# Hybrid decoder layer with a mixture of experts: gates and initial rows are formed tile by tile inside the output projection

**Trace summary.** How to read it: one execution, slowest core, us unless ns; L and a number is a source line. 1 busy time by engine, 2 the same in 40 slices (tenths; PEclk the granted TensorE clock), 3 DMA queues, 4 the chain that set the end, 5 groups by cost and what they waited for, 6 DMA issues and landing times.

```text
span 2161.1 us, 35581 instructions
## 1 busy us (share of the span) xinstructions
PE 2080.2 (96%) x11530; PEld 1681.5 (78%) x11531; DVE 1477.3 (68%) x2291; ACT 1192.9 (55%) x1651; POOL 212.2 (10%) x201
## 2 busy tenths in 40 slices
PE   6999989988999999999999999999999999999997
PEld 4443678866799778877979797977779979888895
DVE  3251486668866787688676767678986666567666
ACT  3241375246645676567564646477764555555545
POOL 2000300012101111011010101011010110101001
PEclk9999999989999999999999999999999999999999
DMA  7000302118966699689686868679996677668556
GB/s 269 1 0 6 144 27 88 40 55 321 357 227 207 231 340 355 194 324 358 232 275 240 268 234 262 231 258 368 336 373 212 194 242 273 185 206 297 188 197 219
DMA packets 203128, 477.39 MB, mean 221 GB/s; under 512 B 14743, under 2 KB 20951, under 8 KB 203024
## 3 DMA queue, kind: packets, MB, share of 16 engines
q1 hardware_dynamic: 185598, 437.69, 55.9%
q0 software_dynamic: 17424, 39.17, 7.5%
q10 hardware_dynamic: 66, 0.02, 0.0%
HBM read 468.99 MB, written 32.11 MB: 232 GB/s over the span
## 4 chain that ended last, share of the span: by engine, by line
PE 71%; DVE 10%; issue 7%; DMA 6%; ACT 4%; DVEq 1%; ACTq 1%; POOLq 1%; SPq 0%; POOL 0%
PE ps L1288 16%; PE ps L1290 16%; PE ps L1289 16%; PE ps L1023 8%; DVE w_lo L1842 4%; DMA out<-y,idx_cur 4%; PE ps L1401 2%; DMA ring<-in_w 1%; PE ps L1168 1%; PE ps L1170 1%; PE ps L1169 1%; PE ps L1282 1%; ACT ring L719 1%; DMA xh<-in_x 1%; DVE xT L1842 1%
## 5 line engine op out<-in xcount | busy, mean ns | idle before, releaser
L890 ACT ACTIVATE w_hi<-ring 128x1024 fp32r<-128x1024 f32 x730 | 781.7, 1121 | 422.1 <-PE ps L1290 370.0
L1842 DVE TENSOR_TENSOR w_lo<-ring,w_hi 128x1024 fp32r<-128x1024 f32 x732 | 862.3, 1220 | 188.3 <-ACT w_hi L890 188.3
L1288 PE MATMUL ps<-xT,w_hi 128*128 128x256 f32 x1248 | 354.2, 284 | 0.0
L1290 PE MATMUL ps<-xT,w_lo 128*128 128x256 f32 x1248 | 353.1, 283 | 0.0
L1289 PE MATMUL ps<-xT,w_hi 128*128 128x256 f32 x1248 | 353.1, 283 | 0.0
L1288 PE MATMUL ps<-w_hi,xT 128*128 128x512 f32 x816 | 323.3, 396 | 13.2 <-issue 6.9
L1289 PE MATMUL ps<-w_lo,xT 128*128 128x512 f32 x816 | 319.5, 392 | 0.0
L1290 PE MATMUL ps<-w_hi,xT 128*128 128x512 f32 x816 | 319.5, 391 | 0.0
L1288 PE MATMUL ps<-w_hi,actT 128*128 128x512 f32 x644 | 262.8, 408 | 0.0
L1290 PE MATMUL ps<-w_hi,actT 128*128 128x512 f32 x644 | 251.6, 391 | 0.0
L1289 PE MATMUL ps<-w_lo,actT 128*128 128x512 f32 x644 | 251.1, 390 | 0.0
(11 more groups left out here) (312 smaller groups left out, 2400.7 us busy)
## 6 DMA issues: line engine op xcount, KB each, us to landing
ring<-in_w SPq DMA_DIRECT2D x390, 1024.0 KB, 7.2
xh<-in_x SPq DMA_DIRECT2D x4, 2048.0 KB, 16.1
work<-in_w_out SPq DMA_DIRECT2D x1, 4096.0 KB, 12.9
token_rows<-uT POOLq DMA_DIRECT2D x8, 512.0 KB, 2.9
out<-xh SPq DMA_DIRECT2D x8, 512.0 KB, 9.1
work<-in_w_in SPq DMA_DIRECT2D x2, 1536.0 KB, 18.0
uT<-in_w_mem_kv SPq DMA_DIRECT2D x1, 2048.0 KB, 14.5
ring<-in_w_in SPq DMA_DIRECT2D x1, 1536.0 KB, 16.9
```

What stands on the lines that cost most here:

```text
L890: act_e.activation(hi, raw, ACT.Copy).then_inc(hi_ready, counted(h, whole))
L1288: pe.matmul(acc, hi, whi, start=first, stop=False, skip_group_check=shared)
L1290: return pe.matmul(acc, lo, whi, start=False, stop=last, skip_group_check=shared)
L1842: return dve.tensor_tensor(lo, x, hi.bitcast(F32), ALU.subtract)
```

**Old kernel.**

- median of 3 runs: 2165.1 us (2160.9 to 2166.31)
- profiled execution, its own time: 2162.8 us
- its span: 2161.1 us
- TensorE busy: 2080.2 us (96%)
- VectorE busy: 1477.3 us (68%)
- ScalarE busy: 1192.9 us (55%)
- GpSimd busy: 212.2 us (10%)
- granted TensorE clock, mean: 0.992

**Task.**

```python
h = h + y @ w_out                       # y: the normed outputs of three head groups; h is 1024 x 1024
xn = rms_norm(h, g_ffn)
logits = xn @ w_router + b_router       # 32 experts
top_vals, top_idx = lax.top_k(logits, 4)
gates = softmax(top_vals)
# for each chosen expert e of a token, with its gate:
a = xn @ w1[e] + b1[e]
out[token] += gate * (clamped_swiglu(a) @ w2[e] + b2[e])
h = h + out
```

**Modification.**

- b2 is loaded early and split into words during attention.
- In tile i of the projection the gates of tile i-2 are formed, split and turned, and the bias products of tile i-3 are made, added to `xh` by VectorE and stored. Tile 5 follows right after the last chunk; only tiles 6 and 7 are left for the stretch after the projection.
- All initial rows are added by VectorE. The identity products on TensorE with ScalarE's copies are gone.
- The one exponential becomes one for each tile, so ScalarE loads the tables of Exp and Sqrt in turn.
- The turn of b1 and its "+1" come ahead of the positions; the pass table follows them directly.
- VectorE makes all six early low words of expert 0, two ahead of the pass table's last steps, four after. GpSimd makes none.
- TensorE reads the pass count before it waits for the last initial rows.

```diff
 # SyncE
+            for k in range(3):
+                sp.dma_start(b2_raw[k * E:(k + 1) * E, :], b2[0]).then_inc(b2_in, 16)
...
+            for t in range(last_gates - 1):
+                store_rows(t)
...
             sp.wait_ge(ttab_ready, 1)
+            sp.wait_ge(init_d, 2 * NT)
             for s in range(4, RAW):
                 load_slot(0, s)
...
+            for t in range(last_gates - 1, NT):
+                store_rows(t)
 # GpSimd
-            for s in range(LEAD_POOL):
-                po.wait_ge(hi_ready, s + 1)
-                po.tensor_tensor(halves_of(w_lo[s][:, :, :]), pairs_apart(part(s)), halves_of(w_hi[s][:, :, :].bitcast(F32)),
-                                 ALU.subtract).then_inc(raw_done[s // 2], 1)
 # ScalarE
             for i in range(NT):
+                if i >= 2:
+                    exponentials(i - 2)
+                    act_e.preload_act_table(ACT.Sqrt)
                 if i + 1 < NT:
                     row_hi(i + 1, 0)
                 if i:
                     take_turned(i - 1)
                 if i + 1 < NT:
                     row_hi(i + 1, 1)
+                if i >= 2:
+                    gate_hi((i - 2,))
+                if i + 1 < NT:
                     row_hi(i + 1, 2)
+                if i >= 2:
+                    take_gates((i - 2,))
                 act_e.wait_ge(op_out, 6 * i + 6)
 # TensorE
+            last_gates = NT - 2
+            def init_bank(t, half):
+                return 6 if t < last_gates - 1 else 4 + half if t == last_gates else half
...
+            def init_product(t, half):
+                if half == 0:
+                    pe.wait_ge(gt_out, t + 1)
...
+                bank, n = init_bank(t, half), 2 * t + half
+                if bank == 6:
+                    pe.wait_ge(xt_out, 2 * t + 4 + 2 * half)
+                    if n:
+                        pe.wait_ge(init_d, n)
...
+                pe.matmul(ps[:, bank, :], gatesT_r[:, t % 2, :], b2_r[:, half * HALF:(half + 1) * HALF],
+                          start=True, stop=True).then_inc(init_mm, 1)
             def turn_row(i, m2):
...
+                if i >= 2 and m2 == 0:
+                    pe.wait_ge(init_d, 2 * min(i - 2, last_gates - 2) + (1 if i < NT - 1 else 2))
                 for a in range(4):
                     m = pe.transpose(ps[:, 6, a * P:(a + 1) * P], xrow[i % 2][:, (4 * m2 + a) * P:(4 * m2 + a + 1) * P],
                                      ident[:, :])
...
             for i in range(1, NT):
                 for n in range(6):
                     chunk(i, n)
-                    if n in (2, 3):
+                    if n == 0 and i >= 3:
+                        init_product(i - 3, 0)
+                    elif n in (2, 3):
                         turn_row(i - 1, n - 2)
                     elif n == 4:
                         route_logits(i - 1)
+                        if i >= 3:
+                            init_product(i - 3, 1)
+                    elif n == 5 and i >= 2:
+                        turn_gates(i - 2, 0)
...
             total = pe.value_load(ttab[0:1, TALL:TALL + 1], min_val=1, max_val=NPASS)
+            pe.wait_ge(init_d, 2 * NT)
             with pe.Fori(0, total) as p:
 # VectorE
+            def init_rows(t, half):
+                dve.wait_ge(init_mm, 2 * t + half + 1)
+                hh = xh[:, t, half * HALF:(half + 1) * HALF]
+                dve.tensor_tensor(hh, ps[:, init_bank(t, half), :], hh, ALU.add).then_inc(init_d, 1)
             def residual(i):
...
                         dve.scalar_tensor_tensor(out=hh, in0=ps[:, 2 * g + half, :], scalar=grp[:, 8 * g + i:8 * g + i + 1],
                                                  in1=hh, op0=ALU.mult, op1=ALU.add).then_inc(op_out, 1)
+                        if g == 0 and half == 0 and i >= 3:
+                            init_rows(i - 3, 0)
+                        elif g == 2 and half == 0 and i >= 2:
+                            gate_lo(i - 2, i - 1)
+                            if i >= 3:
+                                init_rows(i - 3, 1)
                     if i + 1 < NT:
                         row_lo(i + 1, g)
+                    if g == 1 and i >= 2:
+                        gates_of(i - 2, i - 1)
...
             link(dve.tensor_copy(ttab[0:1, TALL:TALL + 1], cum[0:1, E - 1:E]))
-            init_rows(0)
+            for s in range(EARLY_LOW):
+                first_lo(s)
             dve.wait_ge(ttab_ps, 1)
...
+            for t in (last_gates, NT - 1):
+                for half in range(2):
+                    init_rows(t, half)
...
             take_xlo(1, 0, 6)
-            for n in range(1, len(init_halves["d"])):
-                init_rows(n)
...
-            for s in range(LEAD_POOL, LEAD):
-                dve.wait_ge(hi_ready, s + 1)
-                minus_hi(halves_of(w_lo[s][:, :, :]), pairs_apart(part(s)), halves_of(w_hi[s][:, :, :])).then_inc(raw_done[s // 2], 1)
+            for s in range(EARLY_LOW, LEAD):
+                first_lo(s)
```

More of the change, by code:

```diff
@@ L54 @@
 LEAD = 6
-LEAD_POOL = 4
+EARLY_LOW = 2
 WHOLE = (10,)
@@ L138, in hymba_layer @@
         o_sb = ring[:, 6144:6912].rearrange("p (b c) -> p b c", b=2)
-        o_sq = sqtmp[:, 0, :]
+        o_sq = sqtmp[:, 1, :]
         xs = uT[:, 5:9, :]
@@ L148, in hymba_layer @@
         lru_s = xh[:, 0:6, :]
-        ones = sb_early("ones", [P, P])
+        ones = sb_early("ones", [P, 1])
         NH = 14
@@ L159, in hymba_layer @@
         gate_w = sb_early("gate_w", [P, 2, LT, P])
-        lru_words = sb_early("lru_words", [P, 2, LT, P], F32R)
+        gatesT_r = sb_early("gatesT_r", [P, 2, P], F32R)
+        with ExitStack() as below:
+            lru_words = below.enter_context(nc.sbuf_tensor("lru_words", [P, 2, LT, P], F32R))
+        table_tmp = sb_early("table_tmp", [P, 2 * LT * P])
         w_rt = sb_early("w_rt", [P, KD, E])
@@ L164, in hymba_layer @@
         vecs = sb_early("vecs", [P, 64])
-        vrow = sb_early("vrow", [NCOL, P])
+        vrow = ring[0:NCOL, 11776:11776 + P]
         def col(i, n=1):
@@ L182, in hymba_layer @@
         xrT = [uT[:, 9 + i, :].rearrange("p (k t) -> p k t", k=KD) for i in range(2)]
[L185 to L193, removed]
+        lg, ex, mask = (sqtmp[:, 1, i * NT * E:(i + 1) * NT * E].rearrange("p (t e) -> p t e", t=NT)
+                              for i in range(3))
+        posm, gates = (vm[:, a, :].rearrange("p (t e) -> p t e", t=NT) for a in range(2))
+        gates3_r = ring_words[:, 11008:11200].rearrange("p (t k e) -> p t k e", t=2, k=3)
+        gates3 = gates3_r.bitcast(F32)
+        tmpe = table_tmp[:, 0:NT * E].rearrange("p (t e) -> p t e", t=NT)
+        b2_raw = sqtmp[:, 0, :]
+        b2_r = ring_words[:, 9216:10240]
+        b2_top = uT[2 * E:3 * E, GATE + 1, :].bitcast(F32R)
         b1_raw = uT[:, 0:2, :].rearrange("p a b -> p (a b)")
@@ L200, in hymba_layer @@
         early.close()
[L201 to L204, removed]
         with ExitStack() as between:
@@ L266, in hymba_layer @@
         xt_done, xt_out, lg_done, lg_out = map(sem, "xt_done xt_out lg_done lg_out".split())
-        ex_in, ex_done, mask_ready, pos_done, gates_ready, gt_done, gt_out, init_mm, init_a, init_d = map(
-            sem, "ex_in ex_done mask_ready pos_done gates_ready gt_done gt_out init_mm init_a init_d".split())
+        ex_in, ex_done, mask_ready, pos_done, gates_ready, gt_done, gt_out, init_mm, init_d = map(
+            sem, "ex_in ex_done mask_ready pos_done gates_ready gt_done gt_out init_mm init_d".split())
         ptab_ready, ttab_ps, ttab_ready = sem("ptab_ready"), sem("ttab_ps"), sem("ttab_ready")
@@ L446, in _, with store_rows @@
                 load_slot(0, s)
-            sp.wait_ge(op_done, 6 * NT)
-            for k in range(3):
-                sp.dma_start(b2_sb[k * E:(k + 1) * E, :], b2[0]).then_inc(b2_in, 16)
+            def store_rows(t):
+                sp.wait_ge(init_d, 2 * t + 2)
+                sp.dma_start(out[0, t * P:(t + 1) * P, :], xh[:, t, :]).then_inc(init_out, 16)
+            for t in range(last_gates - 1):
+                store_rows(t)
             sp.wait_ge(b1_zero, 1)
@@ L543, in _ @@
                     allow_small_or_imprecise_dtypes=True).then_inc(zeroed, 1)
-            po.wait_ge(gates_ready, 1)
+            po.wait_ge(gates_ready, last_gates + 1)
             po.dma_start(xrows.rearrange("(t p) c -> p t c", p=P)[:, :, D:XW], gates[:, :, :]).then_inc(gates_out, 16)
@@ L764, in _ @@
                     take_o(j - 1)
-                if j == 4:
+                if j == 1:
+                    act_e.wait_ge(b2_in, 48)
+                    act_e.wait_ge(ylru, LT)
+                    act_e.activation(b2_top, b2_raw[2 * E:3 * E, :], ACT.Copy).then_inc(b2_hi, 1)
+                elif j == 2:
+                    act_e.activation(b2_r[0:2 * E, :], b2_raw[0:2 * E, :], ACT.Copy).then_inc(b2_hi, 1)
+                elif j == 3:
```

(173 more changed lines are left out.)

**Outcome.** Slower: a run takes 0.59% more time than it did.

The changed kernel takes 2177.3 us (median of 10 runs, 2172.53 to 2181.97); the kernel before, run beside it, 2164.62 us (10 runs, 2160.9 to 2169.88). The ratio is 1.0059, 95% interval 1.0047 to 1.007: slower by 12.7 us. The profiled execution took 2177.11 us, its span is 2175.4 us (before 2161.1), so the two traces differ by 14.3 us.

A forecast was written before the change was run, and what follows sets the result against it. The prediction took TensorE to bound the projection and a chain of small VectorE, ScalarE and TensorE steps the gap; +11 - 7 = +4 us, less perhaps 1, gave 2168 us (+0.14%), range 2156 to 2178.

The forecast's parts named there:

- +11 us in the projection: Output projection: per tile +0.7 us of TensorE work and +1.5 of bank wait with its latency, in five tiles.
- within 0.3%: Whole kernel: time within 0.3% of the kernel before, chance 0.5; faster by more 0.2, slower by more 0.3.
- The slow edge: Projection: added exponentials, table loads and additions hold the residual chain; a tile costs 4 us more, not 2.2; about 2177 us.
- The earlier bias words fit in ScalarE's idle time: The bias words made earlier, like ScalarE's table loads, were to fit in its idle time; no term in the sum.
- A row's turn waits until VectorE has added a bias product that stands in the same bank of PSUM: Projection, after chunk 2: row i-1's turn waits for row i-3's first-half addition; TensorE stands about 1.3 us per tile.
- The gap gets shorter by 7: Projection's end to first expert product: additions end at 492.4, issue wait shrinks from 5.76 to about 4, -7 us.
- A smoother first expert: Expert loop, first expert: runs smoother after the change, perhaps 1 us less.

**Why the prediction was right in the projection and missed attention.**

The prediction was 2168 us, from +11 us in the projection and -7 in the gap, with "within 0.3%" as the likeliest outcome; the kernel is 0.59% slower, which had a chance of 0.3. 2177.3 us is inside the range (2156 to 2178) by luck. The slow edge stood for projection tiles that cost 4 us more because added work holds the residual chain, "about 2177 us"; the tile costs 2.2 us more, as forecast, and the missing 9 us come from attention, where 13.1 us went and for which the sum had no term.

- **The main cause.** The changed kernel is 12.7 us slower because two waits, one in attention and one in the projection, cost more than the shorter way into the expert loop gives. With b2 loaded ahead of w_out alone, it takes 2172.4 us instead of 2177.3; with VectorE's first bias addition moved ahead of the top-4 choice alone, 2171.8; with both 2164.9, the ratio to the kernel before 1.0004 (0.9991 to 1.0017).
- **"The earlier bias words fit in ScalarE's idle time": this step failed.** ScalarE had the idle time, but the data was not there. The loads of b2 are issued behind the 4 MB of w_out and land 13.3 us later, and ScalarE waits 3.2 us in attention, at its first split of b2. TensorE then works 1.88 us of 6, and its granted clock goes to 0.50, the 1.2 GHz level, up to about 290 us. With b2 ahead of w_out the loads land in 2.6 us, the wait is gone and the clock stays at 1.00 there. Wait and fall cost 6.6 us, the splits themselves 2.7. The Trainium skill, "TensorE: Matmul & The Clock Gate", section "Part 1: The HAM clock gate", tells of the same two levels, chosen by how busy TensorE has been. This first fall agrees, behind 1.88 us of work in 6; the second one (next point) does not, by the profile's count of busy time.
- **A further 4.6 us of attention in the profile of the changed kernel are a second fall of the clock** near 338 us. There the profile counts TensorE busy for 6.00 of 6.00 us. The fall can come without the wait: with b2 ahead of w_out one profiled execution had it and two had not, though the code up to there is the same. But all three profiles with b2 behind w_out have it, so whether the wait makes it likelier is open, and so is its cause. The changed kernel's ten executions spread over 2172.5 to 2182.0 us; the mean clock goes only roughly with the time, 0.984 or 0.985 in the four slowest, 0.985 to 0.988 in the four fastest.
- **A row's turn waits until VectorE has added a bias product that stands in the same bank of PSUM: right, mechanism and size.** TensorE stood 1.3 us in each of five tiles; a tile took 15.97 us instead of 13.8, and the projection grew from 90.1 to 101.0 us, against the forecast +11. With VectorE's addition moved ahead of the top-4 choice it took 93.4: 7.6 us of wait (forecast 7.5) and 3.3 of work (forecast 3.5).
- **"The gap gets shorter by 7": the entry was mis-sized and its return missed.** The table was ready 26.2 us after the projection's end, unmoved as forecast (26.5 before). The last addition came 6.9 us earlier behind the projection's end (forecast 6.3). From there to the first expert product passed 2.3 us instead of 5.0, where the prediction kept 4: the gap shrank by 9.7. (The 5.76 us that it started from are counted from TensorE's last product, at 497.92; the last addition ends at 498.66.) Reading the pass count early is 1.0 of this: with the count read after the wait it was 3.3. The other 1.7 us are not explained.
- **"A smoother first expert": wrong, the loop gave part of it back.** VectorE still has the bias words, four low words (4.63 us) and the one-hot rows to make before it enters the loop, where it forms `sel`, the row that picks the expert's bias. It has `sel` ready 9.9 us after the last addition, before 9.6; TensorE enters 2.7 us sooner behind that addition and then waits 2.7 us. Its clock is at 0.79 and 0.87 in the two windows from 523 to 533, where before it was back at 0.96 to 1.00 from 5 us into the loop on. The first result came 45.2 us after the first product instead of 41.1. So the entry is worth 9.7 - 4.1 = 5.6 us. Putting the four low words back on GpSimd, on top of both other edits, didn't help: VectorE's one-hot rows took 5.88 us beside it instead of 1.65, and the wait was 3.65 us.
- **The added exponentials and table loads cost nothing visible.** ScalarE loads a table (1.28 us) twice for each tile, and the five bank waits vanished without any change there.

The balance of the two traces is +13.1 (attention) +10.9 (projection) -9.7 (gap) +4.1 (first pass) -4.1 (the rest of the loop) = +14.3 us. The -4.1 is not explained; in the traces of the variants the rest took 1613.9 to 1614.3 us, in the changed kernel's 1612.3, before 1616.3.

**What to carry to other kernels.**

When work is moved to an earlier stage, look not only at the engine's idle time there but at where its input stands in the transfer queue: 384 KB behind 4 MB came 10.7 us late, and the cure was the order of two statements. A short wait of one engine can cost more than its length if TensorE runs dry behind it and its clock falls: here 3.2 us cost 6.6. And where two users share a buffer, the step that releases it has to come early in the order of the engine that frees it: the same addition ahead of the choice instead of behind it was worth 5.5 us. An entry that one engine reaches earlier is worth only what the others reach earlier too.

**What the runs showed of the hardware.**

- The granted clock fell to 0.50 while TensorE was counted busy for 6.00 of 6.00 us, during sixteen matmuls of one column that followed 24 of 64 columns, in some executions and not in others with the same instructions at the same time within 0.1 us. "Busy" in the profile is thus no proof that the clock stays. The Trainium skill, "TensorE: Matmul & The Clock Gate", section "Part 1: The HAM clock gate", says that the slow stretch at a kernel's start varies from run to run; here it is a fall in mid-kernel that does.
- Beside a GpSimd subtraction, VectorE's one-hot rows (tensor by scalar, f16) took 3.6 times as long (5.88 against 1.65 us), its float32 subtraction of the bias words 1.7 times (3.93 against 2.28). GpSimd's four subtractions took 11.59 us there, against 9.54 in the kernel before.
